# One padded copy instead of two into the gated feed-forward tile, and the small tiles moved behind the large ones in SBUF

## The diff under test

`gw_hl` gets rows of `WIDE` = 770 columns instead of `TOK` = 768, so that it has the two padding columns between the groups that `cbw` has. ScalarE's high copy and VectorE's subtraction of the rest are then one instruction of 770 columns each instead of one of 256 and one of 512, and the down products read the second group from column 258. The tiles behind `gw_hl` start 192 bytes later (176 bytes rounded up). The tiles `gain`, `ms`, `newton` and `stat` (384 bytes together) are allocated behind the large ones instead of ahead of them. By that `raw`, `split`, `x` and `par` start 384 bytes lower, at 128 bytes behind a multiple of 512; `PH` stays at 77,824, a multiple of 512. Two assertions on the addresses go.

```diff
@@ build: the allocation of SBUF
-        gain = sb("gain", [P, 2, DC, 2])
-        ms = sb("ms", [P, 24])
-        newton = sb("newton", [P, 24])
-        stat = sb("stat", [P, 2, 8])
         raw = sb("raw", [P, RAW_SLOTS, SLAB])
         split = sb("split", [P, SPLIT_SLOTS, 2, SLAB], F32R)
         X_AT = top[0]
-        assert (X_AT - SPLIT_SLOTS * 2 * SLAB * 4) % (4 * P) == 0
         x = sb("x", [P, DC, TOK])
         par = sb("par", [P, NCOLS])
         mod = sb("mod", [P, LAYERS, MODS, 2])
+        gain = sb("gain", [P, 2, DC, 2])
         lam_p = sb("lam_p", [P, LAYERS, 2])
         lam_e = sb("lam_e", [P, LAYERS, 2])
         neg_lam = sb("neg_lam", [P, LAYERS])
+        ms = sb("ms", [P, 24])
         rstd = sb("rstd", [P, 24])
+        newton = sb("newton", [P, 24])
         gsub = sb("gsub", [P, 1])
+        stat = sb("stat", [P, 2, 8])
         PH = top[0]
-        assert PH % (4 * P) == 0
...
-        FW = 48 + 2 * HALF * TOK * 4 / KB
+        FW = 48 + -(-2 * HALF * WIDE * 4 // 32) * 32 / KB
...
-        gw_hl = ph("gw_hl", 48, [P, 2, HALF, TOK], F32R)
+        gw_hl = ph("gw_hl", 48, [P, 2, HALF, WIDE], F32R)
...
-        def apart(g):
-
-            c = 0 if g[0] == 0 else APART
-            return slice(c, c + g[1])
@@ TensorE
             def wide(k, g):
-                return gw_hl[:, 0, k, g[0]:g[0] + g[1]], gw_hl[:, 1, k, g[0]:g[0] + g[1]]
+                c = 0 if g[0] == 0 else APART
+                return gw_hl[:, 0, k, c:c + g[1]], gw_hl[:, 1, k, c:c + g[1]]
@@ ScalarE
-                    for g in BOTH:
-                        ins = nc.scalar.activation(gw_hl[:, 0, m, g[0]:g[0] + g[1]], cbw[:, apart(g)], copy)
-                    ins.then_inc(hi_ready, 1)
+                    nc.scalar.activation(gw_hl[:, 0, m, :], cbw[:, :], copy).then_inc(hi_ready, 1)
@@ VectorE
-                    dve.wait_ge(hi_ready, his.add().now())
-                    for g in BOTH:
-                        high, rest = (gw_hl[:, p, chunk, g[0]:g[0] + g[1]] for p in range(2))
-                        ins = nc.vector.tensor_tensor(rest, cbw[:, apart(g)], high.bitcast(F32), ALU.subtract)
-                    ins.then_inc(hl_ready, 1)
+                    low(cbw[:, :], [gw_hl[:, p, chunk, :] for p in range(2)])
```

## What the kernel has to compute

```python
def conv_ffn(h, p):
    u = h @ p['w_up']                       # 1024 -> 2 * 2816
    C = u.shape[-1]
    u = lax.conv_general_dilated(u, p['conv_w'][:, None, :], window_strides=(1,),
                                 padding=((CONV_W // 2, CONV_W // 2),),   # CONV_W = 3, each token group by itself
                                 dimension_numbers=('NWC', 'WIO', 'NWC'),
                                 feature_group_count=C) + p['conv_b']
    a, b = jnp.split(u, 2, axis=-1)
    return (jax.nn.silu(a) * b) @ p['w_down']
```

## The kernel as it stood

| | us |
|---|---|
| median of 3 runs | 3461.26 (3459.1 to 3461.28) |
| the profiled execution: time | 3461.28 |
| the profiled execution: span | 3459.5 |
| TensorE busy | 3368.4 (97%) |
| VectorE busy | 2092.6 (60%) |
| ScalarE busy | 1320.9 (38%) |
| GpSimd busy | 123.1 (4%) |

### Its profile

How to read it: one execution, slowest core, us unless ns; L and a number is a source line. 1 busy time by engine, 2 the same in 40 slices (tenths; PEclk the granted TensorE clock), 3 DMA queues, 4 the chain that set the end, 5 groups by cost and what they waited for, 6 DMA issues and landing times.

```text
span 3459.5 us, 46015 instructions
## 1 busy us (share of the span) xinstructions
PE 3368.4 (97%) x18212; PEld 2722.8 (79%) x18212; DVE 2092.6 (60%) x3326; ACT 1320.9 (38%) x2106; POOL 123.1 (4%) x70
## 2 busy tenths in 40 slices
PE   7999999999999999999999999998999999999998
PEld 5866778888888887667787888876888887678887
DVE  5856663365576754555546775596566549756643
ACT  4454443333213323544444333445333233632322
POOL 0000000000000000000000000060000006000000
PEclk9999999999999999999999999999999999999999
DMA  6411112211362232101132333321233332123332
GB/s 261 147 49 44 49 42 82 61 55 61 103 237 91 85 116 67 44 19 43 50 97 85 97 97 107 98 85 32 80 97 97 106 105 84 45 67 97 94 100 97
DMA packets 79222, 300.57 MB, mean 87 GB/s; under 512 B 8784, under 2 KB 8912, under 8 KB 77904
## 3 DMA queue, kind: packets, MB, share of 16 engines
q1 hardware_dynamic: 77760, 291.47, 26.2%
q10 hardware_dynamic: 1296, 6.82, 0.5%
HBM read 296.16 MB, written 2.10 MB: 86 GB/s over the span
## 4 chain that ended last, share of the span: by engine, by line
PE 89%; DVE 6%; ACT 2%; issue 1%; DMA 1%; POOL 0%; SPq 0%; DVEq 0%; ACTq 0%
PE ps L763 25%; PE ps L764 24%; PE ps L765 24%; PE ps L1082 2%; PE ps L1124 2%; PE ps L1148 1%; PE ps L1162 1%; PE ps L1169 1%; PE ps L1139 1%; DVE work L2957 1%; PE ps L781 1%; DVE top L2956 1%; PE ps L1025 1%; PE ps L1027 1%; PE ps L1026 1%
## 5 line engine op out<-in xcount | busy, mean ns | idle before, releaser
L2209 DVE TENSOR_TENSOR split<-raw,split 128x1024 fp32r<-128x1024 f32 x406 | 497.1, 1225 | 762.5 <-ACT split L1601 761.8
L1601 ACT ACTIVATE split<-raw 128x1024 fp32r<-128x1024 f32 x436 | 460.2, 1056 | 732.3 <-PE ps L765 661.1
L763 PE MATMUL ps<-h,split 128*128 128x512 f32 x1320 | 521.6, 395 | 0.0
L765 PE MATMUL ps<-h,split 128*128 128x512 f32 x1320 | 514.1, 389 | 0.0
L764 PE MATMUL ps<-h,split 128*128 128x512 f32 x1320 | 513.9, 389 | 0.0
L763 PE MATMUL ps<-h_hl,split 128*128 128x512 f32 (+1 forms) x752 | 285.2, 379 | 10.6 <-DVE h_hl L2289 7.3
L763 PEld LDWEIGHTS ps<-h,split 128*128 128x128 f32 x1320 | 247.9, 188 | 59.3 <-issue 6.9
L764 PEld LDWEIGHTS ps<-h,split 128*128 128x128 f32 x1320 | 247.9, 188 | 53.7 <-issue 3.3
L765 PEld LDWEIGHTS ps<-h,split 128*128 128x128 f32 x1320 | 247.8, 188 | 51.5
L764 PE MATMUL ps<-h_hl,split 128*128 128x512 f32 (+1 forms) x752 | 266.4, 354 | 0.0
L765 PE MATMUL ps<-h_hl,split 128*128 128x512 f32 (+1 forms) x752 | 266.0, 354 | 0.0
(11 more groups left out here) (441 smaller groups left out, 6360.0 us busy)
## 6 DMA issues: line engine op xcount, KB each, us to landing
raw<-wstream SPq DMA_DIRECT2D x442, 512.0 KB, 3.5
ada_t<-ada_w SPq DMA_DIRECT2D x80, 512.0 KB, 4.5
first_w<-ada_first SPq DMA_DIRECT2D x4, 2048.0 KB, 25.6
x<-x_in SPq DMA_DIRECT2D x1, 3072.0 KB, 13.3
x<-x_in ACTq DMA_DIRECT2D x1, 3072.0 KB, 10.9
ada_c<-c_in SPq DMA_DIRECT2D x2, 1024.0 KB, 5.2
out<-x SPq DMA_DIRECT2D x8, 256.0 KB, 2.0
par<-params SPq DMA_DIRECT2D x1, 1345.0 KB, 6.5
```

What stands on the lines that cost most here:

```text
L763: nc.tensor.matmul(o, wh, a[0], start=first, stop=False)
L765: return nc.tensor.matmul(o, wl, a[0], start=False, stop=last)
L1601: nc.scalar.activation(split_of(n)[:, 0, :], raw[:, n % RAW_SLOTS, :], copy).then_inc(hi_split, 1)
L2209: nc.vector.tensor_tensor(split_of(n)[:, 1, :], raw[:, n % RAW_SLOTS, :], split_of(n)[:, 0, :].bitcast(F32), ALU.subtract).then_inc(split_ ...
```

## Timing with the edit

The edit cost 1.3% of the run time.

The kernel after takes 3503.34 us (median of 4 runs, 3500.38 to 3506.4) against 3460.18 us before (4 runs, 3458.73 to 3461.28): 1.0128 times the time, with a 95% interval of 1.0113 to 1.0142, or about 43 us more. The profiled execution has a span of 3503.3 us against 3459.5 us.

A forecast was written before the change was run, and what follows sets the result against it. The prediction took TensorE to bound the kernel wherever the change acts. It summed 3461 us, -1 and +16 for a small address cost per product to 3476 us, range 3458 to 3515.

The forecast's parts named there:

- the term for the addresses: About 13,200 matmuls that load or read split: weight rows crossing a multiple of 512 bytes cost a little each, +16 us.
- The bound: Wide feed-forward stage: TensorE busy 98 to 100% at a granted clock of 0.97 to 1.00, VectorE and ScalarE have room.
- The copies: Copies into gw_hl: about 0.2 us saved per tile, 4 to 5 us each engine, off the path; at most 2 x 0.4 us reaches it.
- The row that was read as evidence: Identity-matrix matmul reading 128 columns, 279 ns against 278 ns aligned: no cost for the moving side, weight side not shown.
- Traffic of other engines: Rival set for the split-only run: DMA, ScalarE and VectorE traffic on raw, x or constants disturbs TensorE; 3460 us, no chance given.

## Afterwards

### Why the prediction was wrong

The direction was right (slower, with TensorE as the bound and the addresses as the reason), and the time of 3503.34 us lies inside the range of 3458 to 3515 us. The point, 3476 us, was off: the addresses were put at +16 us, and the kernel measured +43 us. The step that failed is the term for the addresses, in its size and in its reason. As the reason was wrong, the right direction is in part luck: the same crossings of weight rows, with the activation tiles moved along, cost nothing.

**The main cause.** The change moves the weight buffer `split` to 128 bytes behind a multiple of 512, while the activation tiles of the products stay at multiples of 512. TensorE's 512-column matmuls then start 232.4 ns apart instead of 226.7 ns in steady stretches. Summed over the kernel, the 9,780 products of 512 columns that read `split` (those with `gw_hl` set aside) take 42.8 us more from start to start, of 43.8 us between the two spans. With the addresses changed alone the kernel took 3505.33 us; with the copies changed alone 3460.19 us, against 3458.03 us for the kernel before beside them.

**The bound: right.** The prediction said that TensorE is busy for nearly all of the stage at full clock, and that VectorE and ScalarE have room. It is so after the change as well, at a granted clock of 1.00, 1.00 and 0.98 in the up stretch and the two down stretches of that stage (1.00, 1.00 and 0.97 before). For that reason a few nanoseconds on each matmul reach the end: 43.3 us more busy time, 43.8 us more span. A small part comes back: the start-to-start distances under 260 ns grew by 5.0 ns, which on all 9,780 products would be some 49 us, and 42.8 us were measured, as the longer distances, waits among them, got fewer and shorter.

**The copies: right in effect.** The prediction took about 0.2 us a chunk off each engine, 4 to 5 us in all, and said that it lies off the path. Measured are 0.19 us on ScalarE and 0.15 us on VectorE, 4.1 and 3.3 us over 22 chunks, and nothing of it in the time (1.0004, interval 0.9995 to 1.0014). VectorE's 0.15 us could be read before the change: a mean of 556 ns, twice, against 961 ns for one call of 770 columns.

**The addresses: the reason was wrong.** The prediction held that reading a weight row which crosses a multiple of 512 bytes might cost 1 to 3 ns a product. It costs nothing measurable. With `split` at 256 bytes behind a multiple of 512, where every weight row crosses one, the kernel took 3456.46 us (0.9995 times before); with weights and activations both at 128 bytes behind, 3459.62 us (1.0002). What counts is the distance in SBUF between the weight tile and the activation tile of a product: at 0 and 256 bytes, modulo 512, the pace is 226.7 ns, at 128 and 384 it is 232.4 to 232.7 ns. Moving only the activations by 128 bytes, with all weights in place, cost the same as moving only the weights (3506.04 and 3504.65 us).

**The addresses: the size was guessed.** The prediction multiplied 13,200 matmuls by a cost that no row had measured, and took some 1.2 ns as likeliest. The number of matmuls was nearly right (the trace has 13,410 that read `split`), but not all of them pay. The true factors are 9,780 matmuls of 512 columns at 4.4 ns on average, and nothing for those of 256 columns (330.5 us summed before, 329.5 after), nor for those with `gw_hl`, which alternate between 256 and 512 columns and had a mean of 232.4 ns at 512 columns before the change too. The trace before already held a hint: one fixed distance of 226 or 227 ns without exception in long stretches of 512 columns, but 232.4 ns on average where `gw_hl` mixes 256 and 512, at the same clock. So the pace was not set by the number of columns alone.

**The row that was read as evidence did not bear on it.** The prediction noted that a 128-column matmul whose moving operand starts 8 bytes before a multiple of 512 takes 279 ns against 278 ns, and concluded that the moving side shows no cost. The run with the activations moved alone shows that the moving side costs as much as the weight side. The row could not tell it: it compares matmuls of 128 columns, and already at 256 columns there is no loss; at 512 columns the durations show it too (389 ns before, 394 ns after).

**Traffic of other engines: ruled out.** A rival was that DMA queues, ScalarE and VectorE disturb TensorE when `raw`, `x` and the constants leave their boundaries. With only `split` moved the loss was complete (3504.65 us, 1.0137 times before, interval 1.0120 to 1.0154); with `raw`, `x` and the constants moved as well, and the activations along with the weights, there was none (3459.62 us, 1.0002, interval 0.9992 to 1.0012). The Trainium skill, page "SBUF — State Buffer", section "SBUF: two separate sides", says that TensorE's port waits on no other engine and no DMA; these two runs agree.

**What stays open.** The runs show that the distance counts, not how the chip makes it so. In the trace of the kernel before, the load of the next weights begins 3 to 4 ns after the start of each matmul of `g_hl`, the down products of the later feed-forwards (start us, duration us):

```profile
3400.17 0.39 PE L763 MATMUL ps<-g_hl,split 128*128 128x512 f32 x1
3400.18 0.19 PEld L764 LDWEIGHTS ps<-g_hl,split 128*128 128x128 f32 x1
```

So the load of the weights and the matmul run at the same time. That their two reads get in each other's way at some distances is a reading that fits, and was not tested by itself. The Trainium skill, page "TensorE: Matmul & The Clock Gate", section "Back-to-back issue gap", says that the spacing of matmuls in a stream of loads and matmuls is set by both operations; the equal loss from moving either operand agrees with it. Distances under 128 bytes occur only in the products with the padded `gw_hl`. With the copies changed alone, the six products of a chunk took 1036 to 1068 ns by the chunk's row, against 1050 ns for every chunk before, with an average of 1051 ns; what such a distance does to a long stretch of 512 columns was not run. Nor do the runs say why the 256-column products lose nothing.

### What to carry to other kernels

Where TensorE is the bound, read the start-to-start distance of its matmuls beside the busy share: a busy TensorE can still be 2.5% slower per matmul, with no idle time or wait to show for it. Where products have 512 columns, give weight buffers and the activation tiles that they meet addresses that differ by a multiple of 256 bytes (0 and 256 bytes modulo 512 are what was run here), and check this after any change to what is allocated ahead of them, however small. A tidy-up of allocation order is a change to every stage, and is best timed by itself, apart from the change to the code.

### What the runs showed of the hardware

- In streams of fp32r products with one weight load per matmul the pace depends on the distance between the weight tile and the moving operand in SBUF: 226.67 ns for 512 columns at distances of 0 and 256 bytes modulo 512, 232.4 to 232.7 ns at 128 and 384.
- With matched operands the distances from start to start in the down products of `g_hl` (512 columns, 528 products of three matmuls) are 226 or 227 ns throughout; with 128 bytes between them they repeat a pattern between 228 and 241 ns.
- At 256 columns there is no such loss: mean distances in the wide up products of 120.3 ns with matched operands and 119.6 ns with a distance of 128 bytes.
- Where matmuls of 256 and 512 columns alternate with each other in threes, the 512-column ones take 232.4 ns on average even with matched operands. Rows that start at multiples of 8 bytes left that average at 232.5 ns, but spread the time of the six products of a chunk from 1050 ns for each to between 1036 and 1068 ns, the same for the same row at nearly every pass.
